# Key products with the weights moving past stationary queries, transposed, and scores in groups of two steps

### What does this kernel compute?

```
h = _rmsnorm(x, norm_g)
proj = einsum('bsd,dn->bsn', h, w_in)
q, k, v, f_logit, z_attn, x_lru, z_lru = split(proj)
s = einsum('bhqd,bhkd->bhqk', qb, kh) * scale      # 8 heads of 128
s = s + cq[..., :, None] - c[..., None, :]         # forget gates, causal mask
p = softmax(s)
attn = _rmsnorm(einsum('bhqk,bhkd->bhqd', p, vh)) * silu(z_attn)
u = _causal_depthwise_conv(x_lru, conv_w, conv_b)
r, i = sigmoid(block_matmul(u, w_r) + b_r), sigmoid(block_matmul(u, w_i) + b_i)
lru = _rmsnorm(rg_lru(u, r, i)) * silu(z_lru)
out = _rmsnorm(x + concat([attn, lru]) @ w_out)
```

### What does the change do?

In `keys(u)` the own queries of a head become the stationary operand (64 columns) and the key weights the moving one. A unit now holds four heads and 256 entries of the width, where it held eight heads and 128; two units make a group, which serves two steps. Heads h and h+4 go to the two 64-column tiles. The result has tokens in partitions, so ScalarE copies it to `qk_rows` (`copy_keys`), and `turn_keys(k)` transposes it by four matmuls with `ident` into bank 6, in the order that scores expect. `qk_hi_part` and `qk_lo_part` read bank 6, which is now the only one. `keys` writes banks 7 and 5. ZL 15 moves ahead of the key stage. Gates of a group stand back to back and use banks 3 and 5. Scores of two steps stand close together, with a turn ahead of each.

```diff
-OWN_B = shares([("Q", i) for i in range(12, 16)] + [("ZL", i) for i in range(15)], (3, 3, 3, 2, 2, 2, 2, 2))
+OWN_B = shares([("Q", i) for i in range(12, 16)] + [("ZL", i) for i in range(16)], (3, 3, 3, 2, 2, 2, 2, 3))
...
-        units += [("KT", k), ("ZA", k - 1) if k else ("ZL", KC - 1)]
+        units += [("KT", k)] + [("ZA", k - 1)] * (k > 0)
...
-                dst = bank[:, 6 + k % 2, :].rearrange("p (j h r) -> p j h r", j=TT, h=NH)
-                w = raw(n)
-                for h in range(NH):
-                    q = q_all[:, h, :].rearrange("p (j r) -> p j r", j=TT)
-                    mm = nc.tensor.matmul(dst[:, :, h, :], w[:, h * P:(h + 1) * P], q, start=True, stop=True)
+                if u == 1:
+                    pe.wait_ge(zL_copied, 1)
+                if u >= 2:
+                    pe.wait_ge(rows_ready, u - 1)
+                if u in (5, 7):
+
+                    pe.wait_ge(gate_read, 2 * (u + 1))
+                w = raw(n).rearrange("p (pr g d) -> p pr g d", pr=2, g=2)
+                for pr in range(2):
+                    for g, rows in enumerate(ROWS):
+                        h = TT * g + 2 * half + pr
+                        mm = nc.tensor.matmul(bank[rows, KEY_BANK[half], pr * 2 * P:(pr + 1) * 2 * P], q_all[:, h, :],
+                                              w[:, pr, g, :], start=True, stop=True)
                 mm.then_inc(whole_used, 1)
+
+            def turn_keys(k):
+
+                group, part = divmod(k, 2)
+                pe.wait_ge(rows_ready, 2 * group + 2)
+                if k >= 1:
+                    pe.wait_ge(qk_split, k)
+                dst = bank[:, 6, :].rearrange("p (j g b r) -> p b g j r", j=TT, g=2, b=TT)
+                for b in range(TT):
+                    mm = nc.tensor.transpose(dst[:, b, :, :, :], qk_rows[:, group % 2, b, part * P:(part + 1) * P],
+                                             ident[:].rearrange("p (g j r) -> p g j r", g=2, j=TT))
+                mm.then_inc(qk_turned, 1)
+
+            def gates_b(t):
+
+                pe.wait_ge(rows_ready, 4 if t < GROUP + 2 else 6)
+                gate(t, 0, 3)
+                gate(t, 1, 5)
...
+            keys(0)
+            keys(1)
+            own_step("ZA", 0, 4)
+            turn_keys(0)
+            keys(2)
+            turn_keys(1)
+            own_step("ZA", 1, 4)
+            keys(3)
+            own_step("ZA", 2, 4)
+            pe.wait_ge(x_normed, 2 * GROUP)
+            gates_b(GROUP)
+            scores(0)
+            for group in range(1, KC // 2):
+                if group > 1:
+                    keys(2 * group)
+                    own_step("ZA", 2 * group - 1, 4)
+                    keys(2 * group + 1)
+                    own_step("ZA", 2 * group, 4)
+                if group == 2:
+                    gates_b(GROUP + 2)
+                if group == 3:
                     pe.wait_ge(gate_read, 4 * GROUP)
-                    pe.wait_ge(zL_copied, 1)
                     turn(zq, 3, zL_turned)
-            scores(KC - 2)
+                turn_keys(2 * group)
+                scores(2 * group - 1)
+                turn_keys(2 * group + 1)
+                scores(2 * group)
+                if group < 3:
+                    gates_b(GROUP + 2 * group - 1)
...
+            def copy_keys(u):
+
+                group, half = divmod(u, 2)
+                act.wait_ge(*used(("KT", u)))
...
+                if group >= 2:
+                    act.wait_ge(qk_turned, 2 * (group - 1))
+                activate(qk_rows[:, group % 2, 2 * half:2 * half + 2, :],
+                         bank[:, KEY_BANK[half], :].rearrange("p (b d) -> p b d", b=2), ACT.Copy
+                         ).then_inc(rows_ready, 1)
...
-                if kind == "KT":
+                if (kind, i) == ("KT", 2):
+                    qk_lo_part(1)
+                if kind == "ZA" and i % 2 == 0:
                     qk_lo_part(i)
+                if kind == "ZA" and i >= 8 and i % 2 == 0:
+                    qk_lo_part(i + 1)
```

More of the change, by code:

```diff
@@ L229, in hybrid_layer @@
         probs = sb("probs", [P, TRI_COLS], at_q)
+        qk_rows = sb("qk_rows", [P, 2, 4, 2 * P], at_w)
         zq = own("zq", [P, S])
@@ L359, in hybrid_layer @@
         DECAYS_A = [("ZL", 6), ("XB", 4), ("ZL", 7), ("ZL", 8)]
-        GATES_B = {("ZA", t - 2): t for t in range(GROUP, 2 * GROUP)}
+        GATES_B = (GROUP, GROUP + 1, GROUP + 2, GROUP + 3)
+        KEY_BANK = (7, 5)
         def store(queue, half):
@@ L458, in gate @@
                 if g >= 2:
[L460 removed]
+                    pe.wait_ge(gate_read, g - 1 if t < GROUP else 2 * t)
                 c = slice(which * S + (t % GROUP) * P, which * S + (t % GROUP + 1) * P)
@@ L792, in z_sigmoid, with gates_b @@
                 activate(by_rows(dst[:]), turned(b), ACT.Sigmoid).then_inc(sig, 1)
+            def copy_keys(u):
+                group, half = divmod(u, 2)
+                act.wait_ge(*used(("KT", u)))
+                if u == 0:
+                    act.wait_ge(*used(("XB", 7)))
+                if group >= 2:
[3 more added lines that the diff above has]
+                         ).then_inc(rows_ready, 1)
             def qk_hi_part(k):
-                act.wait_ge(whole_used, WHOLE_AT[AT["KT", k]] + 1)
+                act.wait_ge(qk_turned, k + 1)
                 if k >= 2:
                     act.wait_ge(qk_used, k - 1)
-                activate(qk_hi[:, k % 2, :], bank[:, 6 + k % 2, :], ACT.Copy).then_inc(qk_hi_ready, 1)
+                activate(qk_hi[:, k % 2, :], bank[:, 6, :], ACT.Copy).then_inc(qk_hi_ready, 1)
+            def gates_b(t):
+                gate_sigmoid(t, 0, 3)
+                gate_sigmoid(t, 1, 5)
             def G_part(k):
@@ L847, in after @@
                 if kind == "KT":
+                    copy_keys(i)
+                if (kind, i) == ("KT", 2):
+                    qk_hi_part(1)
+                if kind == "ZA" and i % 2 == 0:
+                    if i == 2 or i == 4:
+                        gates_b(GROUP + i - 2)
+                    if i == 6:
+                        z_sigmoid(zL_turned, 3, zs_L, zL_sig)
                     qk_hi_part(i)
+                    if i == 2 or i == 4:
+                        u_hi(GROUP + i - 1)
                 if (kind, i) == ("ZA", 0):
@@ L868, in after @@
                     mult_sqrt(2 * i - 15)
+                if kind == "ZA" and i % 2 == 0 and i > 0:
+                    qk_hi_part(i + 1)
+                if (kind, i) == ("ZA", 2):
+                    gates_b(GROUP + 1)
+                    u_hi(GROUP + 2)
+                if (kind, i) == ("ZA", 4):
+                    gates_b(GROUP + 3)
                 if (kind, i) == ("ZA", 14):
@@ L1036, in after @@
                     u_lo(GROUP)
[L1037 to L1040, removed]
+                if (kind, i) in (("ZA", 2), ("ZA", 4)):
+                    t = GROUP + i - 2
+                    u_lo(t + 1)
                     gate_input(t)
+                    if i == 2:
+                        u_lo(t + 2)
+                    gate_input(t + 1)
                 if (kind, i) in (("ZA", 10), ("ZA", 11)):
@@ L1228, in qk_lo_part @@
                 dve.wait_ge(qk_hi_ready, k + 1)
-                nc.vector.tensor_tensor(qk_lo[:, k % 2, :], bank[:, 6 + k % 2, :], qk_hi[:, k % 2, :].bitcast(F32),
+                nc.vector.tensor_tensor(qk_lo[:, k % 2, :], bank[:, 6, :], qk_hi[:, k % 2, :].bitcast(F32),
                                         ALU.subtract).then_inc(qk_split, 1)
@@ L1306, in after @@
                     pick_h(i)
-                if (kind, i) == ("ZA", 4):
+                if (kind, i) in (("ZA", 2), ("ZA", 4), ("ZA", 6)):
+                    qk_lo_part(i + 1)
+                if (kind, i) == ("ZA", 5):
                     dve.wait_ge(bias_copied, 1)
@@ L1428 @@
     gates = gates.reshape(2, 2, GROUP, P, P).transpose(1, 3, 0, 2, 4).reshape(2, 1, P, UNIT)
-    w_k = w_in[:, COL_K:COL_K + W].reshape(KC, P, NH, P).transpose(0, 3, 2, 1).reshape(KC, P, UNIT)
+    w_k = w_in[:, COL_K:COL_K + W].reshape(8, 2 * P, 2, 2, 2, P).transpose(0, 3, 5, 4, 2, 1).reshape(KC, P, UNIT)
     shared = {
```

17 lines of the change are left out of this document (4 added, 13 removed).

### What did one profiled run look like?

The page is one execution under the profiler, slowest core; times in us unless marked ns, Lnnn a source line. Parts: engine busy times, 40 slices in busy tenths (PEclk is TensorE's granted clock), DMA queues, the critical chain, the costliest instruction groups (busy, mean ns, idle before and its releaser), DMA issues.

```text
span 325.0 us, 4439 instructions; the slowest of 8 cores (322.1 to 325.0 us)
## 1 busy us (share of the span) xinstructions
PE 305.0 (94%) x1764; PEld 211.9 (65%) x1764; DVE 165.8 (51%) x199; ACT 123.4 (38%) x192; POOL 121.6 (37%) x93
## 2 busy tenths in 40 slices
PE   0789999999999989999999999999999999999991
PEld 0565666645667656656778687877744888888331
DVE  0899974657915513794593304249576322120202
ACT  2534422205136178413353445251237633432102
POOL 6799997400624356891035313369000000000010
PEclk9999999999999999999999999999999999999997
DMA  5998668977366644476999656667599999999922
GB/s 127 340 323 307 211 200 277 315 197 259 121 199 246 236 153 110 189 240 189 298 330 365 220 190 198 200 204 244 167 286 280 345 344 321 312 344 338 348 93 65
DMA packets 23540, 79.05 MB, mean 243 GB/s; under 512 B 2784, under 2 KB 2912, under 8 KB 23520
## 3 DMA queue, kind: packets, MB, share of 16 engines
q1 hardware_dynamic: 22768, 77.34, 73.7%
q10 hardware_dynamic: 752, 1.43, 1.8%
HBM read 78.24 MB, written 0.52 MB: 242 GB/s over the span
## 4 chain that ended last, share of the span: by engine, by line
PE 87%; DVE 7%; DMA 2%; ACT 1%; issue 1%; SPq 0%; ACTq 0%
PE bank L411 14%; PE bank L443 13%; PE bank L413 12%; PE bank L412 12%; PE bank L654 9%; PE bank L548 9%; PE bank L643 5%; PE bank L566 3%; PE bank L569 3%; PE bank L568 3%; DMA raw_ring<-in_x 2%; DVE xT_lo L1074 2%; DVE w_hl_ring L1082 1%; PE bank L487 1%; DVE u L1153 1%; PE bank L488 1%
## 5 line engine op out<-in xcount | busy, mean ns | idle before, releaser
L411 PE MATMUL bank<-xT_hi,w_hl_ring 128*128 128x512 f32 x128 | 52.1, 407 | 12.0 <-DVE w_hl_ring L1100 10.4
L412 PE MATMUL bank<-xT_lo,w_hl_ring 128*128 128x512 f32 x128 | 50.7, 396 | 0.0
L413 PE MATMUL bank<-xT_hi,w_hl_ring 128*128 128x512 f32 x128 | 50.4, 394 | 0.0
L990 POOL TENSOR_TENSOR u_hl<-u,u_hl 128x512 fp32r<-128x512 f32 x8 | 16.8, 2094 | 70.4 <-ACT u_hl L700 70.4
L411 PEld LDWEIGHTS bank<-xT_hi,w_hl_ring 128*128 128x128 f32 x128 | 24.4, 191 | 25.5 <-DVE w_hl_ring L1100 10.4
L443 PE MATMUL bank<-raw_ring,own_g 128*64 128x512 f32 x164 | 40.7, 608 | 0.0
L1082 DVE TENSOR_TENSOR w_hl_ring<-raw_ring,w_hl_ring 128x1024 fp32r<-128x1024 f32 x15 | 25.2, 1682 | 22.4 <-ACT w_hl_ring L700 22.4
L1052 POOL TENSOR_TENSOR y<-y,gain_out 128x512 f32<-128x512 f32 x1 | 1.3, 1267 | 83.9 <-ACT junk L700 83.9
L1229 DVE TENSOR_TENSOR qk_lo<-bank,qk_hi 128x512 fp32r<-128x512 f32 x16 | 11.0, 688 | 40.1 <-ACT qk_hi L700 40.1
L413 PEld LDWEIGHTS bank<-xT_hi,w_hl_ring 128*128 128x128 f32 x128 | 24.5, 191 | 5.4
L412 PEld LDWEIGHTS bank<-xT_lo,w_hl_ring 128*128 128x128 f32 x128 | 24.5, 191 | 4.8
(11 more groups left out here) (196 smaller groups left out, 566.9 us busy)
## 6 DMA issues: line engine op xcount, KB each, us to landing
raw_ring<-in_Q SPq DMA_DIRECT2D x16, 512.0 KB, 6.9
raw_ring<-in_ZL SPq DMA_DIRECT2D x16, 512.0 KB, 6.1
raw_ring<-in_KT SPq DMA_DIRECT2D x11, 512.0 KB, 6.0
raw_ring<-in_ZA SPq DMA_DIRECT2D x9, 512.0 KB, 6.9
raw_ring<-in_XB SPq DMA_DIRECT2D x8, 512.0 KB, 5.6
raw_ring<-in_OL SPq DMA_DIRECT2D x8, 512.0 KB, 5.0
raw_ring<-in_OA SPq DMA_DIRECT2D x8, 512.0 KB, 18.7
raw_ring<-in_x SPq DMA_DIRECT2D x7, 512.0 KB, 8.2
```

Of the source, the lines that this page charges most:

```text
L411: nc.tensor.matmul(dst, a_hi, b_hi, start=start, stop=False)
L412: nc.tensor.matmul(dst, a_hi, b_lo, start=False, stop=False)
L413: return nc.tensor.matmul(dst, a_lo, b_hi, start=False, stop=stop)
```

### How long did it take before?

| | |
|---|---|
| median of 3 runs | 327.17 us (326.9 to 327.85) |
| profiled execution | 326.77 us |
| its span on the slowest core | 325.0 us |
| spans of the 8 cores | 322.1 to 325.0 us |
| TensorE matmul busy | 305.0 us (94%) |
| VectorE, ScalarE, GpSimd busy | 165.8, 123.4, 121.6 us |

### What happened to the run time?

Change in run time: -1.8%.

The changed kernel takes 321.53 us, median of 4 runs (321.15 to 321.81), against 327.15 (326.9 to 327.85) for the kernel before on the same chip: ratio 0.982, 95% interval 0.9803 to 0.9837. The prediction was 321.6. The profiled execution took 321.81 us.

What follows compares the result with a forecast made beforehand. TensorE's instructions and waits bound the key and score stage. Work -10.9 us plus idle 0.4, 3.0 and 1.9 gave -5.6: 321.2 from 326.77, plus 0.4 for the median, 321.6; range 318.2 to 326.2.

Steps and rivals of the forecast that it cites:

- Keys: Key units on TensorE: sixteen at 0.86 us on two 64-column tiles, for 1.93 or 1.73 before; -16.1 us.
- own steps: ZL 15 and ZA 0 to 14 on TensorE: 0.86 us each within runs instead of 1.01; -2.4 us.
- run starts: Mode switches on TensorE, booked as ends of nine runs at 0.15 us, less one that existed before; +1.2 us.
- Turns: Sixteen added turns of four transposes on TensorE, 0.46 us each as they overlap; +7.4 us.
- the rival without overlap: Transposes of a turn don't overlap: 1.09 us a turn instead of 0.46, +10.1 us, 331.7; chance 0.06.
- Gates: Gate pairs on TensorE: three later pairs back to back behind scores at 0.76 + 0.70 us, first keeps 1.65; -0.6 us.
- Copies: Sixteen ScalarE copies of a whole bank, 0.60 us each, hidden beside own steps and scores; no charge.
- First group: TensorE idle 0.4 us before turn 1 and 3.0 before the first gates, which wait for GpSimd's low part and copy 3.
- Last group: Turn 15 waits for VectorE's lo 14, queued behind two scans and four picks: TensorE idle 1.9 us.
- Clock in the hole: Rival: TensorE's clock falls in the 3 us hole before the first gates, +2.9 us, 324.5; chance 0.10.
- The late chain: Rival: turn, hi, turn is late in most groups, 0.8 us in each of seven, +5.6, 327; chance 0.10.

Runs made afterwards that it cites:

- Run 6: Changed kernel with every pass of keys done twice: first key matmul to first output step 94.3 to 95.3 us, for 82.0 to 82.3 unedited at like clock.
- run 5: Changed kernel with every turn transposing its four blocks twice: 345.85 us, ratio 1.0092 to the kernel before.
- run 7: Changed kernel with ScalarE copying the key bank twice from key unit 8 on: four new TensorE waits, together 2.5 us; no total time given.
- Run 11: Changed kernel with one more GpSimd multiplication of 128x512 between the masks of groups 5 and 6, beside VectorE's last two scans: 322.27 us, one execution.
- run 9: Changed kernel unedited, control on a third chip at full clock: 320.93 us against 326.68 for the kernel before, ratio 0.9825.
- run 10: Changed kernel with scores 0 ahead of the first gates and the last convolution tap of groups 4 and 5 earlier: 317.41 us, ratio 0.9724 to before.
- run 3: Changed kernel with seven matmuls of unused result ahead of the first pair of gates, filling TensorE's hole: ratio 0.9902 to the kernel before.
- run 1: Changed kernel unedited, control on a chip of reduced clock: 340.72 us against 343.91 for the kernel before, ratio 0.9913.
- run 8: Changed kernel with scores 0 first, convolution tap earlier, and lo 14 ahead of VectorE's four picks: no ratio; summing matmuls wait 1.74 us on core 2.

### Why was the prediction right, and where it was not?

The time was right within 0.1 us, and the net of the stage to 0.1 (-5.6 forecast, -5.56 measured). But it came out of terms that missed on both sides.

- **Keys** (-16.1), **own steps** (-2.4) and **run starts** (+1.2): right but for 0.3 (-17.0 for -17.3). 0.86 and 1.01 stand in the chain as forecast; keys 1 took 1.08, behind a pause of 0.08. Run 6 shows that the tiles work side by side. A shape that no row had was priced well by two neighbours with the same moving columns. The Trainium skill ("TensorEngine Tiling (Array Packing)", Tiling Modes, Key Properties) says that a change of mode drains the engine. The trace agrees, with 0.15 us at the start of a run and 0.13 behind its end.
- **Turns** (+7.4): 0.46 behind scores is right, and the rival without overlap falls (run 5). The charge for a mode was booked once a run, and is due twice. What stands right behind a run pays too: 0.59 to 0.60 for a turn at 155.37, 197.94, 206.34 and 214.74. The sixteen turns come to about 8.3, not 7.4. This is the mis-sized term of the work, which fell by 9.8 where 10.5 was forecast (the -10.9 without its -0.4 of idle). The rows of before held the price: old keys cost 1.93 behind an own step and 1.73 behind a gate.
- **Gates** (-0.6): -0.5. Two of the three later pairs stand behind scores, as the prediction says of all three, and took 1.44. The other, at 177.86, stands behind an own step and took 1.62. **Scores** (0, no term) fell by 0.6.
- **Copies** (0): right in size, and less safe than I wrote. Copy and handovers of 0.70 beside an own step of 0.86 leave 0.16, and run 7 shows how soon that is used up.
- **First group** (0.4 and 3.0 idle): right in place and cause, 0.49 and 2.29. The chain went as written, table load, column, copy 3, but half a microsecond later than my clock. TensorE came to the gates at 160.83, 1.2 later than my 159.65. 0.6 of that is that its stage began at 151.63; the rest is keys 1, the first turns and the run ends.
- **Last group** (1.9 idle): this step failed in size. "Scans and picks 7.66" took the scans from a row where GpSimd worked beside them. In the new order GpSimd pauses beside them, the scans take 2.40, and turn 15 waits 0.24. Run 11 fills the pause and gets 1.06.
- **Clock in the hole** (a rival, 0.10, +2.9): it happened, on most cores, at 1.57 us. This step of the forecast failed: it left the clock at 1.00. I had argued against a fall that 3.0 us was shorter than most of what came before the fall at the end. That was a reading of one window that could not carry it; behind a hole of 2.29 the clock fell. The Trainium skill ("TensorE: Matmul & The Clock Gate", Why this matters for your kernels) advises against idle gaps between bursts, and runs 9 and 10 agree with it: 80.4 us with the hole and the fall, 76.7 without.
- **The late chain** in most groups: did not happen. The late group's period of 8.40 has no idle in it.

So the forecast overcharged idle by 2.3 (5.3 for 3.02), undercharged work by 0.7 and the clock by 1.6, and the two sides cancel. That the number hit is partly luck: on a core without the fall the stage gains about 7.

### What carries over to other kernels?

Price a stall's surroundings, not only the stall: the duration of a VectorE scan depends on what GpSimd does beside it, so take it from a row with the same neighbour. Where an edit makes TensorE's own queue shorter, look for the first place at which it overtakes its feeders, and see whether ready work can stand there; here exchanging two calls and moving one convolution tap was worth 3.5 us, over half of what the change itself had brought. When the mode of the array changes, charge both the way in and the way out. And where a trace can't price something by its time, look for another mark of it: in run 3 the time of the slowest core said nothing, and the level of the granted clock did.

### What did the runs show of the hardware?

- An idle piece of 2.29 us of TensorE, 0.49 idle shortly ahead of it, was followed by matmuls at twice their duration (0.43 for 0.23), so at 1.2 and not 2.4 GHz, from 164.4 to 167.6 us on core 5. It happened on 5 of 8 cores in one profile and on 7 and 6 of 8 in two others, with the same hole on all. Filled with matmuls that nothing uses, a hole of 1.6 to 2.3 us was followed by no fall, where four cores of its control had one (runs 1 and 3). A hole elsewhere, of 1.7 us, was followed by a fall on 5 of 8 cores (run 8). Why some cores are spared, and all eight in run 7, is open.
- Two scans of 128x512 took 2.40 us with a pause of GpSimd beside them, 3.19 with one GpSimd multiplication in that pause, and 3.83 beside masks without a pause.
- On two of the three chips of the experiments the granted clock went back and forth between 0.81 and 1.00. The kernel before is 5% slower there than on the third (343.9 and 343.2 for 326.7 us), and on the one where it was measured the change gains half as much.
